# A new order from the end of the sparse branch to the first feed-forward layer, and one projection as plain products

## The edit

The projection of the stick-breaking branch (`SB_BR`) is two plain float32 matmuls for each slot, on the stage itself and on an unsplit output `oS`. Its second half uses bank 7. The query of stick-breaking is turned in a late step of the sparse branch and has a place of its own. The low half of the sparse output is made in the next stage. Two gates get their sigmoid as they leave the bank in the sparse branch, one gate product (`MG[3]`) is computed in the merge, and the number of products in each of the 12 steps is given by a list. In the merge, products of the output projection and of the first two feed-forward layers are laid between the transposes; the order of work on ScalarE and VectorE follows. Loads and splits run further ahead of the merge (21 and 6 slots for 17 and 5). No GpSimd work is added.

```diff
+        def whole_slot(pe, g, j, x32):
+
+            x_, b = slots[g.slot[j]], g.banks[0]
+            pe.wait_ge(w_loaded[x_.stage], x_.loaded)
+            if j == 0 and g.use_at[0]:
+                pe.wait_ge(emptied[b], g.use_at[0])
+            for kk in range(2):
+                last = pe.matmul(bank[b][:, :], x32[:, 2 * j + kk, :], staged(x_)[:, kk, :], start=(j == 0 and kk == 0),
+                                 stop=(j == g.nslots - 1 and kk == 1))
+            last.then_inc(w_used, 1)
...
-        MG = [own(tiles("w_mg", g), 4, (g + 1) % 2, OWN) for g in range(6)]
-
-        GLA_BR, SB_BR, NSA_BR = ([own(tiles(n, g), 2, b + g, None) for g in range(2)]
-                                 for n, b in (("w_br_gla", 2), ("w_br_sb", 0), ("w_br_nsa", 4)))
+        MG = [None] * 6
+        for g, b in ((0, 1), (1, 0), (2, 1), (4, 0), (5, 1), (3, 1)):
+            MG[g] = own(tiles("w_mg", g), 4, b, OWN)
+
+        GLA_BR, NSA_BR = ([own(tiles(n, g), 2, b + g, None) for g in range(2)] for n, b in (("w_br_gla", 2), ("w_br_nsa", 4)))
+        SB_BR = [Product("N", tiles("w_br_sb", g), 2, [b], [(None, 512)], whole=True) for g, b in ((0, 0), (1, 7))]
...
-        LOADS_AHEAD = {"kv": 6, "gla": 6, "nsa": 13, "sb": 17, "ffn": 0}
-        SPLITS_AHEAD = {"kv": 1, "gla": 2, "nsa": 5, "sb": 5, "ffn": 0}
+        LOADS_AHEAD = {"kv": 6, "gla": 6, "nsa": 13, "sb": 21, "ffn": 0}
+        SPLITS_AHEAD = {"kv": 1, "gla": 2, "nsa": 5, "sb": 6, "ffn": 0}
...
-        EARLY_MG = 2
-        stream_block("nsa", in_turn([SQ] + MG[:EARLY_MG]))
-        stream_block("sb", in_turn(MG[EARLY_MG:] + GLA_BR + NSA_BR))
-        stream_block("merge", in_turn(SB_BR + WO))
+        EARLY, DURING, LATE_MG = MG[:2], [MG[2], MG[4], MG[5]], MG[3]
+        stream_block("nsa", in_turn([SQ] + EARLY))
+        stream_block("sb", in_turn(DURING + GLA_BR + NSA_BR))
+        stream_block("merge", in_turn([SB_BR[0], LATE_MG, SB_BR[1]])
+                     + [(WO[0], 0), (WO[0], 1), (WO[1], 0), (WO[0], 2), (WO[0], 3), (WO[1], 1), (WO[1], 2), (WO[1], 3)])
...
+        for i, j in ((0, 0), (0, 1), (1, 0), (1, 1), (0, 2), (0, 3), (1, 2), (1, 3)):
+            stream(UP[i], j)
+        for i in range(2, CH):
             for j in range(4):
                 stream(UP[i], j)
-            if i >= 2:
-                stream_down(i - 2)
+            stream_down(i - 2)
...
+                    if s == Q_STEP:
+                        wait_emptied(pe, SV[1], Q_BANK)
+                        wait_emptied(pe, SQ, 0)
+                        for h in range(SH):
+                            last = pe.transpose(bank[Q_BANK][:, h * P:(h + 1) * P], sqt[:, h * P:(h + 1) * P], const("ident"))
+                        last.then_inc(q_turned, 1)
...
-                    empties(act.activation(dst, b[:, :], ACT.Copy, scale=r_key[:, t:t + 1]), g, i)
+                    empties(act.activation(dst, b[:, :], ACT.Sigmoid if g in EARLY else ACT.Copy, scale=r_key[:, t:t + 1]), g, i)
...
-                logs_and_exps(act)
...
+                    if s == Q_STEP + 1:
+                        act.wait_ge(q_turned, 1)
+                        act.activation(sqT[:, :, :].rearrange("p h c -> p (h c)"), bank[Q_BANK][:, :], ACT.Copy,
+                                       scale=SD ** -0.5).then_inc(q_ok, 1)
...
-            mg_steps = [todo[n * len(todo) // STEPS:(n + 1) * len(todo) // STEPS] for n in range(STEPS)]
+            IN_STEP = [3, 3, 1, 1, 1, 1, 1, 1, 0, 3, 3, 2]
+            mg_steps = [todo[sum(IN_STEP[:n]):sum(IN_STEP[:n + 1])] for n in range(STEPS)]
...
+                act.wait_ge(sparse_turned, 1)
+                act.copy(oN[0][:, :, :].rearrange("p j c -> p (j c)"), sparse_out[:, :]).then_inc(sparse_high, 1)
+                out_of_bank(0)
+                logs_and_exps(act)
                 act.copy(triR[:, :], const("tri")).then_inc(fixed, 1)
                 act.copy(strictR[:, :], const("strict")).then_inc(fixed, 1)
...
-                act.wait_ge(q_turned, 1)
-                act.activation(sqT[:, :, :].rearrange("p h c -> p (h c)"), bank[TURN][:, :], ACT.Copy, scale=SD ** -0.5).then_inc(q_ok, 1)
-                logs_and_exps(act)
                 for s in range(STEPS):
-                    if s < N:
-                        out_of_bank(s)
...
-                act.wait_ge(pv, N)
-                act.copy(oS[0][:, :, :].rearrange("p h c -> p (h c)"), bank[OUT][:, :]).then_inc(oh, 1)
-                for g in MG:
-                    wait_emptied(act, g, 0)
-                for n in (0, 4, 2):
-                    act.activation(gates[:, n:n + 2, :], gates[:, n:n + 2, :], ACT.Sigmoid).then_inc(gates_ok, 1)
+                    if s + 1 < N:
+                        out_of_bank(s + 1)
...
+                dve.wait_ge(sparse_high, 1)
+                dve.tensor_tensor(oN[1][:, :, :].rearrange("p j c -> p (j c)"), sparse_out[:, :],
+                                  oN[0][:, :, :].rearrange("p j c -> p (j c)").bitcast(F32), ALU.subtract).then_inc(sparse_low, 1)
                 for s in range(STEPS):
+                    if s < N:
+                        front(s)
...
-                pe.wait_ge(sb_low, 1)
-                for g, j in in_turn(SB_BR):
-                    product_slot(pe, g, j, *oS)
-                for q in range(2):
+                pe.wait_ge(sb_ok, 1)
...
+                for j in range(2):
+                    whole_slot(pe, SB_BR[0], j, oS)
+                for j in range(2):
+                    product_slot(pe, LATE_MG, j, hH, hL)
+                turn_merged(0)
+                for j in range(2, 4):
+                    product_slot(pe, LATE_MG, j, hH, hL)
+                for j in range(2):
+                    whole_slot(pe, SB_BR[1], j, oS)
+                mix_out(0, 0)
+                mix_out(0, 1)
+                turn_merged(1)
+                mix_out(1, 0)
+                mix_out(0, 2)
+                mix_out(0, 3)
+                mix_out(1, 1)
+                mix_out(1, 2)
+                turn_normed(0)
+                mix_out(1, 3)
+                up(0, 0)
+                up(0, 1)
+                turn_normed(1)
+                up(1, 0)
+                up(1, 1)
+                up(0, 2)
+                up(0, 3)
+                up(1, 2)
+                up(1, 3)
...
+                act.wait_ge(sb_valued, NT)
+                act.copy(oS[:, :, :].rearrange("p h c -> p (h c)"), sb_out[:, :]).then_inc(sb_ok, 1)
+                for g in DURING:
+                    wait_emptied(act, g, 0)
+                act.activation(gates[:, 4:6, :], gates[:, 4:6, :], ACT.Sigmoid).then_inc(gates_ok, 1)
+                act.activation(gates[:, 2, :], gates[:, 2, :], ACT.Sigmoid).then_inc(gates_ok, 1)
+                split(3)
+                merged_high(0)
+                split(1)
+                b = wait_bank(act, LATE_MG, 0)
+                empties(act.activation(gates[:, 3, :], b[:, :], ACT.Sigmoid, scale=r_own), LATE_MG, 0)
+                split(4)
+                merged_high(1)
+                split(5)
+                normed_high(0)
+                split(2)
+                normed_high(1)
...
+                gla_part(0)
+                gla_part(1)
+                nsa_part(0)
+                sb_part(0)
+                nsa_part(1)
                 split(2)
+                merged_low(0)
+                split(2)
+                sb_part(1)
+                split(2)
+                merged_low(1)
+                split(2)
+                dve.wait_ge(x_in, 16)
+                dve.wait_ge(g_in, 16)
+                residual(0)
+                split(2)
+                normed_low(0)
+                residual(1)
+                split(2)
+                normed_low(1)
                 dve.wait_ge(sq_done, 1)
                 roots.mean_square(dve)
+                split(3)
```

More of the change, by code:

```diff
@@ L174, in __init__ @@
                 self.g, self.j = g, j
-                self.stage, self.part = stage_order[0], part_order[0]
-                for order in (stage_order, part_order):
+                self.stage, self.part = stage_order[0], None if g.whole else part_order[0]
+                for order in (stage_order,) if g.whole else (stage_order, part_order):
                     order.append(order.pop(0))
@@ L179, in __init__ @@
                 self.stage_before = next((p for p in earlier if slots[p].stage == self.stage), None)
-                self.part_before = next((p for p in earlier if slots[p].part == self.part), None)
+                self.part_before = None if g.whole else next((p for p in earlier if slots[p].part == self.part), None)
                 self.loaded = 16
@@ L191, in build, with __init__ @@
         class Product:
-            def __init__(self, kind, src, nslots, banks, where, ncols=512):
+            def __init__(self, kind, src, nslots, banks, where, ncols=512, whole=False):
+                self.whole = whole
```

(134 more changed lines are left out.)

1 line of the change is left out of this document (removed).

## What the kernel has to compute

```python
h = _rms(x, ln_mix_g[l])
proj = h @ w_in[l]           # 1024 x N_IN; the last 3072 columns are mgate
...
o_gla = _gla(gq, gk, gv, ga, gr, ...)
o_sb = _stick_breaking(sq, sk, sv)      # 4 heads of 128
o_nsa = _nsa(nq, nkc, nvc, nks, nvs, nkw, nvw, ngate, ...)
g_a, g_b, g_c = jnp.split(jax.nn.sigmoid(mgate), N_BRANCHES, axis=-1)
merged = (g_a * (o_gla @ w_br_gla[l]) + g_b * (o_sb @ w_br_sb[l])
          + g_c * (o_nsa @ w_br_nsa[l]))
x = x + merged @ w_out[l]
h = _rms(x, ln_mlp_g[l])
x = x + jnp.square(jax.nn.relu(h @ w_up[l])) @ w_down[l]
```

## Where the time went without the edit

| What | Value |
|---|---|
| median of 3 runs | 558.62 us |
| the profiled execution, its own time | 559.02 us |
| its span on the slowest core (core 7) | 557.1 us |
| spans of the 8 cores | 551.2 to 557.1 us |
| TensorE matmul busy | 517.1 us (93%) |
| VectorE busy | 357.1 us (64%) |
| ScalarE busy | 305.3 us (55%) |
| GpSimd busy | 108.2 us (19%) |
| DMA, all queues | 100.89 MB, mean 181 GB/s |

### Profiler output for the unedited kernel

The page is one execution under the profiler, slowest core; times in us unless marked ns, Lnnn a source line. Parts: engine busy times, 40 slices in busy tenths (PEclk is TensorE's granted clock), DMA queues, the critical chain, the costliest instruction groups (busy, mean ns, idle before and its releaser), DMA issues.

```text
span 557.1 us, 6977 instructions; the slowest of 8 cores (551.2 to 557.1 us)
## 1 busy us (share of the span) xinstructions
PE 517.1 (93%) x2621; PEld 426.8 (77%) x2621; DVE 357.1 (64%) x457; ACT 305.3 (55%) x432; POOL 108.2 (19%) x56
## 2 busy tenths in 40 slices
PE   2999997899999999999989999989998798999997
PEld 2998865575888788777778888877787677788886
DVE  3945798333342913824365466507999898999993
ACT  4914882736120222340253447767787867878881
POOL 1000000000000846653433037890000000000000
PEclk9999999999999999998999999999999989999999
DMA  8960726598431521432042227856598979999981
GB/s 220 324 189 6 184 81 179 173 285 248 144 108 39 123 94 39 109 99 91 10 152 76 77 63 229 288 182 209 180 298 264 319 211 314 309 339 333 314 302 39
DMA packets 30605, 100.89 MB, mean 181 GB/s; under 512 B 5787, under 2 KB 6043, under 8 KB 30572
## 3 DMA queue, kind: packets, MB, share of 16 engines
q1 hardware_dynamic: 30572, 100.45, 58.5%
HBM read 98.79 MB, written 0.60 MB: 178 GB/s over the span
## 4 chain that ended last, share of the span: by engine, by line
PE 39%; DVE 9%; ACT 4%; issue 2%; ACTq 0%; DVEq 0%
PE bank L289 27%; DVE wl L266 5%; PE bank L1419 4%; PE bank L1404 2%; ACT wh L254 1%; PE bank L1677 1%; PE bank L1376 1%; PE bank L1701 1%; PE bank L1898 1%; DVE ssp L1797 1%; PE bank L1380 1%; ACT sB L1506 1%; ACT pT L1480 1%; DVE mtmp L1987 0%; DVE sa L1814 0%
## 5 line engine op out<-in xcount | busy, mean ns | idle before, releaser
L254 ACT CAST wh<-stage 128x1024 fp32r<-128x1024 f32 (+1 forms) x144 | 146.9, 1044 | 70.7 <-PE bank L289 58.9
L266 DVE TENSOR_TENSOR wl<-stage,wh 128x1024 fp32r<-128x1024 f32 (+1 forms) x128 | 151.3, 1213 | 52.4 <-ACT wh L254 50.7
L289 PE MATMUL bank<-wh,hH 128*128 128x512 f32 (+2 forms) x272 | 109.8, 404 | 15.9 <-DVE hL L819 10.3
L289 PE MATMUL bank<-wh,hL 128*128 128x512 f32 (+2 forms) x272 | 104.5, 384 | 0.0
L289 PE MATMUL bank<-wl,hH 128*128 128x512 f32 (+2 forms) x272 | 104.5, 384 | 0.0
L266 POOL TENSOR_TENSOR wl<-stage,wh 128x1024 fp32r<-128x1024 f32 x32 | 77.3, 2432 | 31.7 <-ACT wh L254 30.6
L252 POOL TENSOR_TENSOR wh<-stage,one 128x1024 fp32r<-128x1024 f32 x15 | 29.0, 1936 | 236.4 <-POOLq L516 180.0
L289 PEld LDWEIGHTS bank<-wh,hH 128*128 128x128 f32 x272 | 52.9, 194 | 27.9 <-DVE hL L819 10.3
L289 PEld LDWEIGHTS bank<-wl,hH 128*128 128x128 f32 x272 | 52.6, 193 | 9.4
L289 PEld LDWEIGHTS bank<-wh,hL 128*128 128x128 f32 x272 | 53.0, 195 | 6.9
L289 PE MATMUL bank<-hH,wh 128*128 128x512 f32 x128 | 51.5, 402 | 0.0
(11 more groups left out here) (315 smaller groups left out, 841.8 us busy)
## 6 DMA issues: line engine op xcount, KB each, us to landing
stage<-w_up SPq DMA_DIRECT2D x32, 512.0 KB, 8.5
stage<-w_down SPq DMA_DIRECT2D x32, 512.0 KB, 11.5
stage<-w_mg SPq DMA_DIRECT2D x24, 512.0 KB, 4.8
xt<-xt SPq DMA_DIRECT2D x8, 512.0 KB, 12.0
stage<-w_gv SPq DMA_DIRECT2D x8, 512.0 KB, 13.6
stage<-w_gk SPq DMA_DIRECT2D x8, 512.0 KB, 9.9
stage<-w_sk SPq DMA_DIRECT2D x8, 512.0 KB, 4.8
stage<-w_sv SPq DMA_DIRECT2D x8, 512.0 KB, 4.2
```

The costliest lines, as they stand in the source:

```text
L254: ins = eng.copy(dst, src)
L266: eng.tensor_tensor(WL[x_.part][:, :, 0:n], staged(x_), WH[x_.part][:, :, 0:n].bitcast(F32), ALU.subtract).then_inc(w_low[x_.part], 1)
L289: last = pe.matmul(dst, lhs, rhs, start=(j == 0 and n == 0), stop=(j == g.nslots - 1 and n == 5))
```

## Forecast, written ahead of the run

The prediction took VectorE to bound the kernel until well into the first feed-forward layers, and TensorE from 478.90 us. Terms -3 - 5.3 - 3 + 1.8 + 1 = -8.5 us took 558.6 to about 550 us, 8 in 10 between 543 and 556.

## Measured

The edit cost 0.94% of the run time.

The kernel after takes 563.35 us (median), the kernel before beside it 557.97 us: a ratio of 1.0094 (95% interval 1.0080 to 1.0108), so it is slower by 0.94%. The forecast was 550 us, faster. Some executions of every kernel fall in a slower state with a lower clock on some cores; the medians here are of all executions, the ratios and intervals of the others alone, so a ratio is not the quotient of two medians. The profiled execution after has a span of 562.0 us on core 4.

A forecast was written before the change was run, and what follows sets the result against it.

The forecast's parts named there:

- -5.3 us: Stick-breaking projection: four slots no longer split save 4.6 us on VectorE, the dropped low half of its input about 0.7 us.
- +1.8 us: Stick-breaking projection: a plain slot costs TensorE 1.82 us against 1.36 us split, so four slots add 1.8 us.
- VectorE sets the pace up to about 478 us: From the end of the sparse branch until well into the first feed-forward layers, VectorE bounds the kernel; TensorE from 478.90 us.
- what is won before 478.90 us shifts the whole tail: Tail after 478.90 us: matmuls alone, bound by TensorE; earlier gains shift all of it, nothing is won inside.
- About -3 us: Start of stick-breaking: the query is turned and copied earlier, so first scores (374.64) need not wait; about 3 us saved.
- -3 us: Merge: interleaving one gate product, output projection and first two layers fills idle time of both engines; about 3 us saved.
- +1 us: Sparse branch: sigmoids among exponentials need up to four table loads of 1.28 us; some 1 us reaches the chain.
- The strongest way to the other side: ScalarE's table loads (+5 us) and splits starving TensorE (+6 us of waits) give 561 us; slower by over 0.5%: 0.06.

## Looking back

### Why the prediction was wrong

The main cause of the outcome: the kernel after stops its own loads. A slot that is split gives its stage back when VectorE has made the low half; an unsplit one only when TensorE has used it, at 434 to 445 us. The loads are issued in order from one queue, and four of them waited 18.4 us in all (the longest 10.3 us) for the plain product. So from 410 to 440 us 125 GB/s were loaded in place of 287. This did harm in two ways. The gain of the norm, behind those loads in the queue, was issued 11.7 us later, and on five of the eight cores VectorE waited 4.2 to 5.1 us for it. And late feed-forward weights came on the chain of waits of six cores, since behind 480 us both kernels load at 328 to 329 GB/s with the DMA engines full and nothing could be caught up. The plain projection alone, put into the old order, made the kernel slower by 1.17% (1.0117, interval 1.0095 to 1.0140). The change with stages of its own for those four slots came to 0.9989 of the time before (0.9949 to 1.0028), in place of 1.0094; that kernel also had four stages more in all.

A second cause is the list of products per step, 3, 3 and then ones and a nought: it bunches six splits at the start of stick-breaking (3.50 and 3.49 us on the chain of waits), goes with a granted clock of 0.50 from 390 to 394 us, and frees stages slowly in the middle. Levelled alone, it brought the changed kernel from 1.0094 to 1.0006 (0.9968 to 1.0044), although the queue still waited 17.1 us for the plain product. Both cures together came to 0.9980 (0.9965 to 0.9995). They overlap, since either lets the loads flow, so the slowdown cannot be divided exactly between the two.

Point by point:

- "-5.3 us" for four slots no longer split and one low half less was the step that failed. VectorE's busy time from 370 us to the end did fall, from 161.3 to 156.2 us, but the splits that were left out had also given the stages back early, and the sum had nothing for that. With the "+1.8 us" for plain matmuls, the plain projection alone should have won some 3.5 us; alone in the old order it took 565.57 us beside 559.11 us. In the full change most of the saved work lay from 410 to 440 us (26.95 to 22.89 us), where it did not advance the splits of later slots.
- That VectorE sets the pace up to about 478 us held where the loads flowed. With stages of their own for the unsplit slots, VectorE is busy 20.10 of the 21.2 us before the matmuls run without a pause, and with 6.9 us of its work left out as well they began 2.4 us earlier. With the queue stopped, the late gain held VectorE up on five cores, and no wait for a load was in the prediction.
- That what is won before 478.90 us shifts the whole tail took the tail to be bound by TensorE alone. It held wherever the loads kept up: the tail takes 75.1 us on every core of the kernel before, and as long with stages of their own for the unsplit slots. It failed in the kernel after on six of eight cores, where loads of feed-forward weights were late: the tail took 78.8 us on the slowest core (480.02 to 558.83 us), of which 1.5 us is the lower clock behind the last wait, and 76.3 us as a mean. In the kernel before the DMA engines were full there too (share 1.00, 328 GB/s from 480 to 540 us), but no load was on a chain. The larger loss, 3.6 us as a mean, came ahead of the tail.
- "About -3 us" for the early query held at its place: the first scores began at 371.1 us instead of 374.6 us.
- "-3 us" for filling the merge: the first feed-forward product came 3.5 us earlier than before (458.4 for 461.9 us) on the slowest cores, though the merge had one gate product more. That is about what the early query had won already. As a mean of the eight cores it came only 0.5 us earlier. With stages of their own for the unsplit slots it came 4.9 us earlier on the slowest core, and 4.2 us of this were lost again up to 478 us on VectorE's list.
- "+1.8 us" for plain matmuls: a plain slot took 1.72 us and a split one 1.36 us, so +1.4 us. Right in kind, a little too much.
- "+1 us" for table loads is not settled. Two of them (1.28 us each) are on the chain near the change of stages, at 359.14 and 373.83 us. The first did no harm that shows, as the last transposes of the sparse branch began at 369.97 us, against 370.44 us before. The second stands ahead of the first splits of stick-breaking, and no run leaves it out.
- The strongest way to the other side was seen in new waits and table loads on ScalarE, with 561 us. That the number was near the measured 563 us was luck: no run shows ScalarE as the one that starves TensorE there.

What stays open: with all slots split again, the new order was still slower than before, by 0.58% (interval 0.19 to 0.98%). Its loads from 410 to 440 us were thin as well, at 194 GB/s, which fits the list of products, but the list was not levelled in that kernel, and its VectorE order was fitted by hand. Nor was it measured what four more stages would give the kernel before.

### What to carry to other kernels

Before a step that frees a buffer is taken out, ask when the buffer will then be freed and which loads stand behind it in the same queue: 4.6 us of saved splits cost some 18 us of stopped loads. A stage whose chain is all matmuls can still have its DMA engines full; look at the DMA share there and count the bytes that must have arrived by its start. A load that an engine needs next (here the gain of a norm) should not stand behind loads that wait for buffers. And look at all cores: the slowest one showed the late weights, others the late gain.

### What the runs showed of the hardware

- A plain float32 matmul of 128x128 weights with 512 columns took 0.86 us (3.43 us for four, which the trace records as eight), against 0.23 us for a rounded one, so unsplit weights cost 1.26 times the three rounded matmuls in TensorE time.
- 512 KB loads issued into full DMA engines landed late: the median was 16.2 us for w_down after, 11.5 us before, at the same 328 to 329 GB/s from 480 to 540 us. The 512 KB of the gain took 7.8 us to land on the slowest core after and 8.4 us before; in the run with the levelled list, where it was issued at 442.88 us, it took 10.5 us.
- With TensorE idle for most of 386 to 390 us (0.61 of 4 us busy), the granted clock from 390 to 394 us was 0.50 after, the lower of its two levels (1.2 of 2.4 GHz); before, where TensorE was busy 3.03 of the 4 us, it stayed at 1.00. Late in the kernel after, TensorE was busy 0.37 us from 544 to 546 us, the granted clock from 546 to 548 us was 0.51, and 48 matmuls took 12.39 us that take 10.93 us at the full clock.
